# Router products and token square sums with the residual as moving operand, turned to tokens once per layer

### What is the reference?

```python
def modulate(x, g, shift, scale):
    xf = x.astype(jnp.float32)
    y = xf * lax.rsqrt(jnp.mean(xf * xf, axis=-1, keepdims=True) + EPS) * g.astype(jnp.float32)
    y = y * (1.0 + scale.astype(jnp.float32)) + shift.astype(jnp.float32)
    return y.astype(x.dtype)

def expert_choice_ffn(h, w_router, w_gate, w_up, w_down):
    B, n, D = h.shape
    cap = EC_CAPACITY_FACTOR * n // N_EXPERTS
    logits = jnp.einsum('bnd,de->bne', h, w_router).astype(jnp.float32)
    aff = jax.nn.softmax(logits, axis=-1)
    g, idx = lax.top_k(aff.transpose(0, 2, 1), cap)
    xs = jax.vmap(lambda hb, ib: hb[ib])(h, idx)
    a = jnp.einsum('becd,edf->becf', xs, w_gate)
    u = jnp.einsum('becd,edf->becf', xs, w_up)
    y = jnp.einsum('becf,efd->becd', jax.nn.silu(a) * u, w_down)
    y = y * g[..., None].astype(y.dtype)
    return jax.vmap(lambda yb, ib: jnp.zeros((n, D), yb.dtype).at[ib.reshape(-1)].add(yb.reshape(-1, D)))(y, idx)

# in layer i, after the mixer's output ox:
        x_new = x + g1 * ox
        x_new = x_new + g2 * expert_choice_ffn(modulate(x_new, norm2_g[i], sh2, sc2),
                                               w_router[i], w_gate[i], w_up[i], w_down[i])
```

### What does the change do?

- The router products and the token sums of squares exchange their operands. The residual tile (or its squares) of 128 x 256 is now the moving operand; 32 columns are stationary: the 16 router columns with the 16 that lie behind them, or 32 columns of ones. Each side writes rows 64s to 64s+32 (logits) and 64s+32 to 64s+64 (sums) of one bank.
- When all tiles are in, ScalarE copies the bank to SBUF and TensorE turns it to tokens by two transposes (`pe_turn_logits`), between the two halves of the residual's own transposes; root and logits read the turned bank.
- The shift products and their copy move from the front of the output projection to the front of the mixer; `pe_warm(11)` there becomes 7 in layer 0 and 9 in layer 1.

```diff
@@ -1830,6 +1830,7 @@
         lg, aff = routed[:, 288:352], routed[:, 352:416]
         r4, st = routed[:, 416:420], routed[:, 420:440]
         sq_tok = [wk[:, i * 256:(i + 1) * 256] for i in range(4)]
+        by_expert = wk[:, 1024:1280]
         router = lambda l: sm("w_router", 128 * l, 128 * l + 128).rearrange("p (k n) -> p k n", k=8)
 
         def dve_router(l):
@@ -1863,15 +1864,22 @@
                 pe.wait_ge(*before).wait_ge(*at(("wrs", l)))
             ps = bank["logits", l]
             for s in range(n):
+                o = s * 128 + j * 16
                 pe.wait_ge(*at(("x", ("mix", l), s, j)))
-                for t in range(2):
-                    o = 16 * (t * n + s)
-                    pe.matmul(ps[:, o:o + 16], src[s][:, j, t * 128:(t + 1) * 128], wrs[:, s, j, :], j == s == t == 0, False, True)
+                pe.matmul(ps[64 * s:64 * s + 32, 0:256], routed[:, o:o + 32], src[s][:, j, :], j == 0, j == 7, True)
+            for s in range(n):
                 pe.wait_ge(*at(("sq", ("mix", l), s, j)))
-                for t in range(2):
-                    o = 64 + t * n + s
-                    ins = pe.matmul(ps[:, o:o + 1], sq_tok[(n * j + s) % 4][:, t * 128:(t + 1) * 128], ones[:, 0:1], False, j == 7 and s == n - 1 and t == 1, True)
-                ins.then_inc(*P.mark(("by token", l, s, j)))
+                pe.matmul(ps[64 * s + 32:64 * s + 64, 0:256], ones[:, 0:32], sq_tok[(n * j + s) % 4], j == 0, j == 7, True).then_inc(
+                    *P.mark(("by token", l, s, j)))
+
+        def pe_turn_logits(l):
+
+            n = 64 * sides_of[l]
+            ps, before = fg.take(("token logits", l), ("token logits out", l))
+            pe.wait_ge(*before).wait_ge(*at(("logits out", l)))
+            for t in range(2):
+                ins = pe.transpose(ps[:, t * n:(t + 1) * n], by_expert[0:n, t * 128:(t + 1) * 128], ident[0:n, 0:n])
+            ins.then_inc(*P.mark(("token logits", l)))
 
         def pe_mixer(l):
             P.begin(f"mixer{l}")
@@ -1882,10 +1890,11 @@
                 if side == l:
                     pe_warm(5 if l else 6)
                 pe_stats(("mix", l, side), acc[side], [previous(l, side)])
+            pe_shift_logits(l)
             hr, lr = (lambda q, s, t: ("nH", ("mix", l, s), q)), (lambda q, s, t: ("nL", ("mix", l, s), q))
             mxH = lambda q, s, t: m2H[:, q, s, t * 128:(t + 1) * 128]
             mxL = lambda q, s, t: m2L[:, q, s, t * 128:(t + 1) * 128]
-            pe_warm(11)
+            pe_warm(9 if l else 7)
             run(pe_tokens(("kv", l), "w_in", (l,), 8, mxH, mxL, both, hr, lr, fg))
             jobs = [pe_tokens(("mq", l), "w_in", (l,), 4, mxH, mxL, some, hr, lr, bg), pe_tokens(("fp", l), "w_in", (l,), 0, mxH, mxL, some, hr, lr, bg)]
             pe_jobs.add(*jobs)
@@ -1979,7 +1988,6 @@
 
             def ready(x):
                 return lambda q: (("mf" + x, l, last) if q < 2 else ("mp" + x, l, last) if q < 4 else ("mv" + x, l, last, q - 4))
-            pe_shift_logits(l)
             j = 0
             for _ in pe_dense(("m_out", l), "w_out", (l,), list(range(8)), 8, lambda q: m2H[:, q, 0:nside, :], lambda q: m2L[:, q, 0:nside, :],
                               ready("H"), ready("L"), fg, per=1, width=256 * nside):
@@ -2095,6 +2103,7 @@
             for side in (1, 0):
                 dve_norm(("mix", l, side), src[side], s1[:, 8 * side:8 * side + 8], rooms[side], lambda k: m2H[:, k, side, :], lambda k: m2L[:, k, side, :],
                          mod(l, 0, side), far_room if side else wk8)
+            dve_shift_logits(l)
             two = lambda a: a.rearrange("p (t f) -> p t f", t=2)
             for i in range(4):
                 g = sm("kg" if i > 1 else "qg", 128 * l, 128 * l + 128)
@@ -2173,7 +2182,6 @@
                 s, h = units[n]
                 dve_parts(m2L[:, 4 + h, s, :], bank["mPV", l, n][:, 0:256], m2H[:, 4 + h, s, :], ("mvH", l, s, h), ("mvL", l, s, h))
             dve_jobs.finish()
-            dve_shift_logits(l)
 
             def take(j, n):
                 for s in range(nside):
@@ -2216,12 +2224,12 @@
             last = nside - 1
             hot, Y, PgT = hots[l], Ys[l], PgTs[l]
             hid = hids[l]
-            mixed, projected = (("mfL", l, last), ("mpL", l, last), ("mvL", l, last, 3)), (("by token", l, last, 7),)
+            mixed, projected, turned_out = (("mfL", l, last), ("mpL", l, last), ("mvL", l, last, 3)), (("by token", l, last, 7),), (("token logits", l),)
             early, late1, late2 = (W.slots[(W.turn + i) % 3] for i in range(3))
             if l == 0:
                 W.begin([early, 4, 5, 6, 3, late1, late2], {4: mixed, 5: mixed, 6: mixed, 3: projected})
             else:
-                W.begin([early, 4, 5, 6, late1, late2, 3, 7, 8], {4: mixed, 5: mixed, 6: mixed, 3: projected, 7: projected, 8: projected})
+                W.begin([early, 4, 5, 6, late1, late2, 3, 7, 8], {4: mixed, 5: mixed, 6: mixed, 3: projected, 7: projected, 8: turned_out})
             R = 16 * nside
 
             def rows(side, hf):
@@ -2230,6 +2238,7 @@
                                   [("x", ("mix", l), side, hf * 4 + 3)], bg, ("rowsL", l, side, hf, t))
 
             rows(0, 0)
+            pe_turn_logits(l)
             rows(0, 1)
             ps, before = fg.take(("affT", l), ("affT out", l))
             pe.wait_ge(*before).wait_ge(*at(("aff", l)))
@@ -2316,8 +2325,10 @@
             w, xs = xs_of(l)
             nj, groups = 2 * nside, 4 // nside
             n = 2 * nside
-            act.wait_ge(*at(("by token", l, nside - 1, 7)))
-            act.activation(r4[:, 0:n], bank["logits", l][:, 64:64 + n], ACT.Sqrt, bias=sm("eps"), scale=1.0 / D).then_inc(*A.mark(("token root", l)))
+            act_copy(by_expert[0:32 * n, :], bank["logits", l][0:32 * n, 0:256], [("by token", l, nside - 1, 7)], ("logits out", l))
+            act.wait_ge(*at(("token logits", l)))
+            act.activation(r4[:, 0:n], bank["token logits", l][:, 0:64 * n].rearrange("p (i c) -> p i c", c=64)[:, :, 32], ACT.Sqrt, bias=sm("eps"),
+                           scale=1.0 / D).then_inc(*A.mark(("token root", l)))
             act.activation(junk[:, 0:1], sm("eps"), ACT.Exp).then_inc(*A.mark())
             act.wait_ge(*at(("lg", l)))
             act.activation(aff[:, 0:16 * n], lg[:, 0:16 * n], ACT.Exp).then_inc(*A.mark(("aff exp", l)))
@@ -2377,8 +2388,8 @@
             for t in range(2):
                 for s in range(nside):
                     i = t * nside + s
-                    dve.scalar_tensor_tensor(lg[:, 16 * i:16 * i + 16], bank["logits", l][:, 16 * i:16 * i + 16], r4[:, i:i + 1], by_shift[:, s, :],
-                                             ALU.mult, ALU.add).then_inc(*V.mark(("logits out", l)))
+                    dve.scalar_tensor_tensor(lg[:, 16 * i:16 * i + 16], bank["token logits", l][:, 64 * i:64 * i + 16], r4[:, i:i + 1], by_shift[:, s, :],
+                                             ALU.mult, ALU.add).then_inc(*V.mark(("token logits out", l)))
             dve.wait_ge(*V.now()).tensor_reduce(st[:, 0:n], rows16(lg), AX.X, ALU.max).then_inc(*V.mark())
             dve.wait_ge(*V.now()).tensor_tensor(rows16(lg), rows16(lg), bc(st[:, 0:n].unsqueeze(2), [128, n, 16]), ALU.subtract).then_inc(*V.mark(("lg", l)))
```

### Where does the old version spend its time?

How to read it: one execution, slowest core, us unless ns; L and a number is a source line. 1 busy time by engine, 2 the same in 40 slices (tenths; PEclk the granted TensorE clock), 3 DMA queues, 4 the chain that set the end, 5 groups by cost and what they waited for, 6 DMA issues and landing times.

```text
span 2283.8 us, 30557 instructions
## 1 busy us (share of the span) xinstructions
PE 1954.9 (86%) x13502; PEld 1393.4 (61%) x13502; DVE 929.5 (41%) x1596; ACT 684.9 (30%) x1090; POOL 4.1 (0%) x11
## 2 busy tenths in 40 slices
PE   7999999889898999999999888878889976566666
PEld 5589999878776999866774332324256843232323
DVE  5776655667665665664441010101065511010101
ACT  5345544553424454544422100000034310000000
POOL 0000000000000000000000000000000000000000
PEclk9999999899999999999999999999999988788878
DMA  6664445441457445512226999999932689999998
GB/s 262 239 263 154 169 162 188 156 167 56 185 221 281 167 148 181 206 41 111 111 111 287 428 427 428 428 427 428 428 137 111 260 355 426 428 427 427 427 427 339
DMA packets 44788, 606.56 MB, mean 266 GB/s; under 512 B 5104, under 2 KB 5232, under 8 KB 6768
## 3 DMA queue, kind: packets, MB, share of 16 engines
q1 hardware_dynamic: 43488, 597.61, 64.3%
q0 software_dynamic: 880, 4.98, 0.7%
q10 hardware_dynamic: 288, 2.02, 0.2%
HBM read 603.54 MB, written 1.05 MB: 265 GB/s over the span
## 4 chain that ended last, share of the span: by engine, by line
PE 52%; DMA 28%; DVE 13%; ACT 6%; issue 2%; SPq 0%; DVEq 0%; ACTq 0%
PE ps L85 51%; DMA m_more<-moe_up 10%; DMA m_ring<-moe_up 5%; DMA m_ring<-moe_down 3%; DVE m_WL L94 2%; DMA m_moe_sc<-moe_gate 2%; DMA m_side_slot<-moe_down 2%; DMA m_more<-moe_down 2%; DMA m_more<-moe_gate 1%; DMA m_ring<-moe_gate 1%; ACT m_WH L91 1%; ACT m_mix_sc L91 1%; DVE m_od_low L100 1%; DMA m_ring<-ev_in 1%; PE ps L88 1%
## 5 line engine op out<-in xcount | busy, mean ns | idle before, releaser
L94 DVE TENSOR_TENSOR m_WL<-m_ring,m_WH 128x1024 fp32r<-128x1024 f32 (+1 forms) x277 | 330.0, 1202 | 262.6 <-ACT m_WH L91 261.8
L85 PE MATMUL ps<-m_more,m_moe_sc 128*32 128x256 f32 (+1 forms) x1648 | 317.4, 538 | 80.6 <-DMA m_more<-moe_up 51.7
L91 ACT ACTIVATE m_WH<-m_ring 128x1024 fp32r<-128x1024 f32 (+1 forms) x277 | 282.4, 1034 | 132.2 <-PE ps L85 120.8
L85 PE MATMUL ps<-m_ring,m_moe_sc 128*32 128x256 f32 (+1 forms) x1104 | 244.8, 549 | 57.2 <-DMA m_ring<-moe_gate 28.3
L85 PEld LDWEIGHTS ps<-m_more,m_moe_sc 128*32 128x32 f32 (+1 forms) x1648 | 119.0, 141 | 226.7 <-issue 115.0
L85 PE MATMUL ps<-m_nH,m_WH 128*128 128x256 f32 x936 | 234.5, 287 | 18.3 <-ACT m_WH L91 18.3
L85 PE MATMUL ps<-m_nL,m_WH 128*128 128x256 f32 x936 | 234.5, 288 | 9.1 <-DVE m_nL L100 8.9
L85 PEld LDWEIGHTS ps<-m_nH,m_WH 128*128 128x128 f32 x936 | 181.0, 193 | 22.0 <-ACT m_WH L91 20.1
L85 PEld LDWEIGHTS ps<-m_nL,m_WH 128*128 128x128 f32 x936 | 181.1, 193 | 12.7 <-DVE m_nL L100 11.9
L85 PEld LDWEIGHTS ps<-m_ring,m_moe_sc 128*32 128x32 f32 (+1 forms) x1104 | 89.0, 143 | 149.8 <-issue 76.4
L91 ACT ACTIVATE m_moe_sc<-ps 32x512 f32<-32x512 f32 (+3 forms) x86 | 40.1, 472 | 385.9 <-PE ps L85 374.6
(11 more groups left out here) (307 smaller groups left out, 3199.2 us busy)
## 6 DMA issues: line engine op xcount, KB each, us to landing
m_more<-moe_up SPq DMA_DIRECT2D x37, 2048.0 KB, 26.6
m_more<-moe_gate SPq DMA_DIRECT2D x33, 2048.0 KB, 26.7
m_more<-moe_down SPq DMA_DIRECT2D x29, 2048.0 KB, 23.6
m_ring<-moe_gate SPq DMA_DIRECT2D x26, 2048.0 KB, 25.0
m_ring<-moe_down SPq DMA_DIRECT2D x25, 2048.0 KB, 26.7
m_ring<-ada SPq DMA_DIRECT2D x24, 2048.0 KB, 7.5
m_ring<-moe_up SPq DMA_DIRECT2D x22, 2048.0 KB, 25.6
m_ring<-ffn_down SPq DMA_DIRECT2D x16, 1408.0 KB, 6.0
```

Source lines behind the costliest of these rows:

```text
L85: return Issued() if self.dry else self.e.matmul(out, lhsT, rhs, start=start, stop=stop, skip_group_check=skip)
L91: return Issued() if self.dry else self.e.activation(*a, **k)
L94: return Issued() if self.dry else self.e.tensor_tensor(*a)
```

### How fast was the old version?

| | before |
|---|---|
| median of 3 | 2280.72 us (2279.51 to 2283.62) |
| profiled execution, span | 2283.8 us |
| TensorE products busy | 1954.9 us (86%) |
| TensorE weight loads busy | 1393.4 us (61%) |
| VectorE busy | 929.5 us (41%) |
| ScalarE busy | 684.9 us (30%) |
| chain that ended last | PE 52%, DMA 28%, DVE 13%, ACT 6%, issue 2% |

### What was predicted before the run?

TensorE was taken to set the time in the output projections, experts' weight transfers after them. 9.5 + 2.6 + 3.7 + 1.8 - 4.4 = 13.2 us, so 2280.7 to 2267.5 us, range 2262 to 2275.

### Faster or slower?

Change in run time: -0.43%.

| | before | after |
|---|---|---|
| median of 7 | 2282.08 us (2279.51 to 2288.76) | 2272.68 us (2269.83 to 2277.58) |
| ratio | | 0.9957, 95% interval 0.9944 to 0.9970 |
| profiled execution, span | 2283.8 us | 2268.5 us |
| TensorE products busy | 1954.9 us | 1938.6 us |
| TensorE weight loads busy | 1393.4 us | 1363.5 us |

The kernel became faster by 0.43%, 9.8 us of 2282 (6.8 to 12.8 us by the interval). The two profiled executions lie 15.3 us apart, more than the change is worth: VectorE's first reciprocal of the norm at the start of the second block's first mixer stands at 976.28 us before and at 970.20 us after, so 6.1 us of the difference arose ahead of the stretches that the change touches. What follows therefore compares lengths of stretches, not positions.

A forecast was written before the change was run, and what follows sets the result against it.

The forecast's parts named there:

- TensorE is the limit here, and time saved ahead of the experts reaches the end: Output projections: unbroken TensorE stretches of 68.89 us (layer 0) and 36.26 us (layer 1); time saved there counts one for one.
- The four column groups overlap: Token products of the output projection: four products of 32 stationary columns lie in four column groups, eight records taking 0.44 us.
- A tile costs 0.55 us instead of 1.90, so 1.35 us less: Layer 0's output projection: a tile's token products with the switch; 9.5 us saved in all, layer 1 2.6 us.
- The shift products leave the path, 3.7 and 1.8 us: Ahead of the output projection: moving the shift products away saves 3.7 us in layer 0 and 1.8 us in layer 1.
- The turn of the logits to tokens costs 2.2 us in each layer: Before the root: the turn waits behind 16 transpose records of 1.94 us, so 2.2 us are lost, twice.
- The front of the mixer is worth nothing either way: Front of the mixer: moved shift products replace warming products of about the same length, so the effect is zero.
- the largest term, layer 0's token products: Layer 0's output projection: seven tiles at 1.35 us give 9.4 us, 9.5 us saved with the last tile.
- The case named as the way to a slower kernel: Groups do not overlap, a tile costs 1.7 us; moved shift products delay the mixer 5 us: about 2284 us; slower 0.03.

### Why the prediction held in direction and range, and was 3.4 us too high in the gain

The main cause of the outcome is the exchange of operands in the output projection of layer 0. A tile's token products took 1.90 us of TensorE there, eight products that each loaded 128 columns to move 16 or 1; they now take 0.57 us in four column groups side by side. The period of a tile fell from 7.27 to 6.23 us, on a path on which TensorE alone ended last. With the exchange and the turn alone the kernel took 0.9972 of the time before (95% interval 0.9960 to 0.9983), a gain of about 6.4 us of the 9.8 us measured; with the moved shift products alone it took 0.9982 (0.9972 to 0.9991), a gain of about 4 us. The forecast was 13.2 us of gain, 2267.5 us in a range of 2262 to 2275; measured were 2272.68 us and 9.8 us of gain. Point by point:

- **TensorE is the limit here, and time saved ahead of the experts reaches the end: right.** The root of the tokens in layer 0 stands 15.6 us earlier in the profile after (6.1 us of it from ahead of the change), and expert 0's last products (1226.32 before, 1210.71 after) still 15.6 us. The stream of expert weights took it over: the chain's DMA piece begins at 1247.17 before and 1231.56 after and lasts 17.00 and 17.08 us.
- **The four column groups overlap: right.** The four products start within 0.01 us. The Trainium skill, TensorE: Matmul & The Clock Gate, section The mechanism, has tiles in different parts of the array run at the same time; the trace agrees.
- **A tile costs 0.55 us instead of 1.90, so 1.35 us less: this step failed in size.** It took the rate at which the experts run many such products in a row and left 0.1 us for the change of form. The period of a tile fell by 1.04 us in layer 0: over a tile without token products (5.44 us) they cost 1.83 us before and 0.80 us after. The rate of the products was right, 0.44 us for a tile's four; the price of the change of form was too low. Of the cost that remains, 0.35 us is paid once for each block of token products, whatever it holds: when two tiles' products were issued together, which makes three blocks fewer between tile 0 and tile 7, that stretch fell by 1.05 us. In layer 1 the forecast was 0.43 us for each tile and the trace shows 0.15 us (0.92 / 6), where the old products were half as many and a block costs 0.27 us all the same; what the rest of that difference comes from was not measured. The Trainium skill, TensorEngine Tiling (Array Packing), section Key Properties, says that changing the tiling mode drains TensorE. The trace agrees with a loss at the change: 0.35 us without any wait ahead of the first load of 32 columns in layer 0. That it is a drain, no run here shows. Forecast for the two layers were 9.5 and 2.6 us (for layer 1 the rounded 0.9 and 0.5 us of the forecast make 2.4 us in six tiles); measured 7.65 (6.23 + 1.42) and 0.96 us.
- **The shift products leave the path, 3.7 and 1.8 us: this step failed, by 3.4 us, as much as the step above (3.5 us).** The forecast took them off a chain of unbroken TensorE work. They were on that chain because TensorE was never idle, but they stood in front of products that need the pooling branch's last result, which goes from TensorE through VectorE, ScalarE and VectorE. Without them TensorE waits there: in the kernel after the projection's first product runs at 1110.13, but the stream of products goes on only from 1112.78. They gave back 2.06 us in layer 0 and 0.00 us in layer 1. With them put back in the changed kernel, the stretch from the end of attention to the root of the tokens stayed at 35.34 us in layer 1 and rose by 2.06 us, from 60.87 to 62.93, in layer 0.
- **The turn of the logits to tokens costs 2.2 us in each layer: this term was too high.** The 1.94 us of transposes behind the token products were both halves of the residual's transposes, and the turn stands between the halves, so it waits for 8 records and not 16. The root moved from 0.04 to 1.28 us behind the last token product in layer 0, and from 0.03 to 1.33 us in layer 1: 2.5 us in all, not 4.4.
- **The front of the mixer is worth nothing either way: missed, on the good side.** In the kernel before, TensorE was idle for 1.62 us ahead of layer 0's key and value projection, and the granted clock fell to 0.50 (1.2 GHz) in its first microseconds. In the changed kernel the clock falls earlier, and the slow stretch lies in the warming products, whose results nobody reads. These then take 9.05 us for 14 records, where 22 took 9.65 us at full clock, and so fill the idle time; the projection starts 12.39 us behind the first reciprocal instead of 11.10, but at a clock of 1.00. The net is 1.09 us in layer 0, 1.10 us with the moved shift products alone, and 0.07 us with the exchange alone. Nobody had planned where the clock falls: this gain is luck, though it repeated in all three kernels that have the move. That the clock is the cause is borne out by one execution of the kernel before with two more warming products in layer 0 and three more in layer 1: its projection ran at 1.00, and the two starts took 44.94 us instead of 46.55 and 34.21 instead of 36.46. 0.77 us in layer 1 look alike but appeared as well, as 0.74 us, in a kernel whose layer-1 start is that of the kernel before, so they are not shown to be the change's.

The sum by the trace: 7.65 + 0.96 from the token products, 2.06 from the shift products, -2.54 for the turns, 1.09 and 0.77 at the starts, in all 10.0 us. Against the forecast's 13.2 us the token products fell short by 3.5 us and the shift products by 3.4; the turns cost 1.9 us less, and the starts, counted as nothing, gave 1.9 us.

The range held because the largest term, layer 0's token products, was 80% right, and by luck as well: two unforeseen errors of 1.9 us each offset half of the two misses. Without them the gain would have been some 6.3 us and the time, reckoned from the forecast's 2280.7, 2274.4 us, just inside the range. The case named as the way to a slower kernel, column groups that do not overlap, did not occur.

### What carries over to other kernels?

A product that keeps a busy engine busy is not yet worth its time: look at what the next product in line waits for, and take off the part that would be a wait without it. Here that was 1.6 of 3.7 us in one layer and all of 1.8 us in the other. When thin products are packed into column groups between full ones, count a block as its length plus a fixed price for the change of form (here 0.27 to 0.35 us), and issue several at once where buffers allow. Compare two profiles by lengths of stretches between the same instructions: 6.1 of 15.3 us here came from ahead of the place where the change acts.

### What did the runs show of the hardware that was not expected?

TensorE's granted clock fell while TensorE was busy. In the kernel after, at the front of layer 0, these are the windows of the shift products (16 moving columns, from 970.03) and of the warming products behind them (512 moving columns, from 974.11); the last idle time, 1.20 us, had ended at 969.07:

```profile
970.00:972.00 2.00, 2.00 (x20) 1.00 0.66 274
972.00:974.00 2.00, 2.00 (x15) 0.72 0.03 8
974.00:976.00 2.00, 2.00 (x5) 0.50 0.00 0
976.00:978.00 2.00, 2.00 (x4) 0.50 0.00 0
978.00:980.00 2.00, 2.00 (x4) 0.57 0.00 0
980.00:982.00 2.00, 2.00 (x6) 1.00 0.00 0
```

By these windows the granted clock is at 0.50 for about 6.8 us in all, an estimate, with TensorE 100% busy. In front of layer 0's output projection the same shift products left it at 1.00 in the kernel before; in the kernel before with two more warming products in front of the mixer it fell to 0.50 at their end, although TensorE had been busy without a gap since 1103.94, for 11 us and more, and that cost 1.65 us. In layer 1 the new wait for the pooling branch at the start of the output projection left the clock at 1.00 in the changed kernel; with two tiles' token products issued together, the same wait was followed by 0.50, at a cost of 1.40 us. So whether the clock falls at such a place differs between executions and kernels, and a gain or loss of one to two microseconds at one place needs a second run before it is put down to the code. What sets it is left open here.

The copy that the turn needs adds nothing to the path in layer 0: ScalarE's 0.38 us from 1162.29 run beside the loads of the 8 transpose records ahead of the turn, 1162.18 to 1163.00.
